# Four pairs of seven block products for the eight z projections, and an earlier round trip of the head rows

**Profile.** One profiled execution on the slowest core, in us unless ns is written; L12 is line 12 of the kernel. 1 busy time (PEld: TensorE's weight loads), 2 busy tenths in 40 slices (PEclk: granted clock), 3 DMA queues, 4 the chain that ended last, 5 costly groups with the idle time before them and its releaser, 6 DMA issues. The chain is left out here.

```text
span 575.7 us, 13023 instructions
## 1 busy us (share of the span) xinstructions
PE 537.8 (93%) x5284; PEld 409.5 (71%) x5284; DVE 276.5 (48%) x803; ACT 152.8 (27%) x408; POOL 135.6 (24%) x218
## 2 busy tenths in 40 slices
PE   7999999999999999999999999999999959699974
PEld 6899999877788776779899888656455535265432
DVE  2767668782532626335766244534524231405045
ACT  3258465316851012133200123210111101010105
POOL 6587677013020081033224132000000000000001
PEclk9999999999999999999999999999998989889998
DMA  9735444657984154745387898899999999999992
GB/s 275 220 112 158 129 160 148 211 174 276 313 233 161 12 159 163 221 142 151 109 274 299 350 425 299 344 408 422 397 422 420 421 418 421 422 418 420 405 374 93
DMA packets 81229, 158.02 MB, mean 274 GB/s; under 512 B 11166, under 2 KB 65067, under 8 KB 68979
## 3 DMA queue, kind: packets, MB, share of 16 engines
q1 hardware_dynamic: 78604, 153.69, 72.8%
q10 hardware_dynamic: 2567, 3.51, 2.0%
HBM read 149.40 MB, written 7.96 MB: 273 GB/s over the span
## 5 line engine op out<-in xcount | busy, mean ns | idle before, releaser
L1426 PE MATMUL ps<-arena 128*128 128x288 f32 x480 | 122.6, 410 | 0.9 <-DVE arena L2341 0.7
L1426 PEld LDWEIGHTS ps<-arena 128*128 128x128 f32 x480 | 89.4, 190 | 26.5 <-issue 2.3
L2090 PE MATMUL ps<-arena 128*32 128x256 f32 x1024 | 64.7, 411 | 15.2 <-DMA arena<-in_w_up_dram 13.6
L1433 PE MATMUL ps<-arena 128*128 128x144 f32 x616 | 78.3, 287 | 0.0
L1433 PEld LDWEIGHTS ps<-arena 128*128 128x128 f32 x616 | 76.3, 190 | 2.4 <-issue 1.9
L2090 PEld LDWEIGHTS ps<-arena 128*32 128x32 f32 x1024 | 37.8, 118 | 40.1 <-issue 24.6
L906 POOL TENSOR_TENSOR arena<-arena 128x512 f32<-128x512 f32 x2 | 2.5, 1274 | 207.2 <-ACT arena L1339 207.2
L2366 DVE SCALAR_TENSOR_TENSOR ps<-arena,ps 128x312 f32<-128x312 f32 x72 | 39.1, 544 | 2.2 <-ACT ps L1026 0.9
L1379 PE MATMUL ps<-arena 128*128 128x128 f32 (+7 forms) x162 | 26.7, 284 | 7.4 <-DVE arena L3052 5.1
L2005 PE MATMUL ps<-arena 128*128 128x128 f32 x256 | 32.3, 279 | 0.7 <-DVE arena L3030 0.6
L2005 PEld LDWEIGHTS ps<-arena 128*128 128x128 f32 x256 | 29.8, 192 | 3.6 <-issue 2.5
(11 more groups left out here) (438 smaller groups left out, 807.9 us busy)
## 6 DMA issues: line engine op xcount, KB each, us to landing
arena<-in_w_gate_dram SPq DMA_DIRECT2D x32, 1024.0 KB, 12.9
arena<-in_w_up_dram SPq DMA_DIRECT2D x32, 1024.0 KB, 16.6
arena<-in_w_down_dram SPq DMA_DIRECT2D x28, 1024.0 KB, 17.0
arena<-in_w_in_dram SPq DMA_DIRECT2D x26, 1024.0 KB, 5.7
out_dram<-arena SPq DMA_DIRECT2D x9, 512.0 KB, 7.2
arena<-in_w_branch_delta_dram SPq DMA_DIRECT2D x4, 1024.0 KB, 5.8
arena<-in_w_out_dram SPq DMA_DIRECT2D x4, 1024.0 KB, 5.2
arena<-in_state_delta_dram SPq DMA_DIRECT2D x7, 512.0 KB, 8.5
```

The costliest lines, as they stand in the source:

```text
L1426: last = mm(ps[n % 2][:, 0:T], w[:, k, P * (n % 2):P * (n % 2) + P], hT[:, k, :], start=(k == 0), stop=(k == KD - 1))
L1433: last = mm(to[:, 0:HT], left[:, k, :], right[:, k, :], start=(first and k == 0), stop=(k == HK - 1), skip_group_check=True)
L2090: last = mm(to[CAP * e:CAP * e + CAP, 0:FE], xgT[:, k, CAP * e:CAP * e + CAP], w[e][:, k, :], start=(k == 0), stop=(k == KD - 1))
```

**Old kernel.**

- median of 3 runs: 578.21 us (578.18 to 578.73)
- the profiled execution's own time: 577.42 us
- its span, mean granted TensorE clock: 575.7 us, 0.982
- PE, DVE, ACT, POOL busy, share of the span: 93%, 48%, 27%, 24%
- DMA over the span: 158.02 MB, mean 274 GB/s

**Task.**

```python
h = rmsnorm(x, norm1_w)
proj = jnp.einsum('btd,de->bte', h, w_in)
u_pool, u_qkv, b_raw, a_raw, z, gate_pool, gate_delta = jnp.split(proj, SPLITS, axis=-1)
y_pool, pool_buf_new = pool_mix(u_pool, pool_buf, pos0, w_pool, pool_scale)
qkv, conv_buf_new = causal_conv(u_qkv, conv_buf, w_conv)
...
o, s_new = gated_delta_chunked(q, k, v, g, beta, s0, chunk)
o = rmsnorm(o, o_norm_w) * jax.nn.silu(z.reshape(B, T, N_HEADS, HEAD_DV).astype(f32))
...
merged = jax.nn.sigmoid(gate_pool) * branch_pool + jax.nn.sigmoid(gate_delta) * branch_delta
x = x + jnp.einsum('btd,de->bte', merged, w_out)
x = x + hier_moe(rmsnorm(x, norm2_w), w_router_group, b_router_group, w_router_expert,
                 b_router_expert, w_gate, w_up, w_down)
```

**Patch.** The z pairs become items 14 to 17 of `FAST`: four calls of `fast_pair`, with banks 3 and 4 for the last two products of each, the pool mixes inside and behind the first and two heads' `prep` in each other one. The sums of weights take slots 4 and 5, so the ring has four slots until item 17. The z chunks are left raw and get their Silu later, in three pieces, among the gate evacuations. The rows of head h+1 are added (`prep_rows`) ahead of head h+1's preparation. `head_rows` goes ahead of `store_conv`. Below is the diff with one line of context.

```diff
...
-FAST = range(1, NQKV // 2)
+QKV_FAST, Z_FAST = range(1, NQKV // 2), range(N_Z // 2, N_GATE // 2)
+FAST = (*QKV_FAST, *Z_FAST)
 SQUARES_AT = (2, 4, 7, 8)
...
 SUM2, SUM4, SUM7, SUM5, SUM6 = range(1, 6)
-SLOT_OF = [i % 4 if i < NQKV // 2 else i % RA for i in range(A_ITEMS)]
+SLOT_OF = [i % 4 if i < Z_FAST.stop else (2, 3, 0, 1, 4, 5)[i % RA] if i < Z_FAST.stop + RA else i % RA for i in range(A_ITEMS)]
...
 LEAD_GATES = 9
-Z_AHEAD = 2
+Z_SILU_AT = {4: slice(0, 3), 6: slice(3, 6), 8: slice(6, H)}
 LATE_GATES = range(N_GATE + LEAD_GATES, N_PROJ)
...
 STORE_AT = (IN_ITEMS + BP_ITEMS + 1, IN_ITEMS + BP_ITEMS + 3)
-MIX_BANK = (7, 4)
-CONV_AT = NQKV // 2 + RA
-ROWS_AT = NQKV // 2 + RA
-DIAG_AT = (N_GATE + 2) // 2 + RA - 1
+MIX_BANK = (7, 5)
+CONV_AT = NQKV // 2 + 4
+ROWS_AT = NQKV // 2 + 4
+DIAG_AT = N_GATE // 2 + RA - 1
...
         parts = zT.rearrange("p c t -> p (c t)")[:, 0:6 * HT].rearrange("p (j u t) -> p j u t", j=2, u=3)
+        zparts = gT.rearrange("p c t -> p (c t)")[:, 0:6 * HT].rearrange("p (j u t) -> p j u t", j=2, u=3)
+
+        def pair_parts(i):
+            return (zparts if i in Z_FAST else parts)[:, i % 2]
+
+        def pair_banks(i):
+            return (ps[3], ps[4]) if i in Z_FAST else (ps[4], ps[5])
...
                     sp.dma_start(new_pool_sample[0, :, 0:PBUF - TD, :], cache_pool[0, :, TD:PBUF, :]).then_inc(S["out_dma"], 16)
-                if i == RA + 15:
+                if i == RA + 13:
                     sp.wait_ge(S["memsets"], 1)
                     sp.dma_start(x_image, X[:, 0:2 * H * TILE]).then_inc(S["diag"], 16)
+                if i == ROWS_AT:
+                    head_rows()
                 if i == CONV_AT:
...
                     store_pool()
-                if i == ROWS_AT:
-                    head_rows()
                 if i - CONV_AT in (2, 3):
...
                 pool.wait_ge(ring_in[SLOT_OF[i]], 16 * loads_in(SLOT_OF[i], i + 1))
-                if i - 2 in FAST:
-                    pool.wait_ge(S["proj"], product(i - 2, P4))
+                before = [j for j in FAST if j < i and sums_slot(j) == sums_slot(i)]
+                if before:
+                    pool.wait_ge(S["proj"], product(before[-1], P4))
                 nc.gpsimd.tensor_tensor(s1, a21, a22, ALU.add).then_inc(S["pads"], 1)
...
             old_columns(1)
-            for i in FAST:
+            for i in QKV_FAST:
                 raw_copy(2 * i - 2)
...
                 raw_copy(2 * i - 1)
-                if i + 1 in FAST:
+                if i + 1 in QKV_FAST:
                     sum_weights(i + 1)
...
                     pcT[:, g, :].rearrange("p (b r) -> p b r", b=BD)).then_inc(S["e_cache"], 1)
+                if g % 2 == 1:
+                    sum_weights(Z_FAST[g // 2])
...
+            sum_weights(Z_FAST[2])
             pool.wait_ge(S["conv"], NQKV)
...
             nc.gpsimd.memset(XT, 0.0).then_inc(S["memsets"], 1)
+            sum_weights(Z_FAST[3])
             pool.wait_ge(S["diag"], 16)
...
                         nc.scalar.activation(C[n % 2][:, 0:TS], src[:, TP:T], ACT.Copy).then_inc(S["proj_free"], 1)
-                elif n < N_GATE:
-                    nc.scalar.activation(zT[:, n - N_Z, :], src[:, 0:T], ACT.Silu).then_inc(S["proj_free"], 1)
                 else:
...
                 act.wait_ge(S["proj"], product(i, P1))
-                nc.scalar.activation(parts[:, i % 2, 0], ps[0][:, 0:HT], ACT.Copy).then_inc(S["proj_free"], 1)
+                nc.scalar.activation(pair_parts(i)[:, 0], ps[0][:, 0:HT], ACT.Copy).then_inc(S["proj_free"], 1)
...
+
+            def z_first_tokens(i):
+
+                act.wait_ge(S["proj"], product(i, P2))
+                nc.scalar.activation(zT[:, 2 * i - N_Z, 0:HT], ps[0][:, 0:HT], ACT.Copy).then_inc(S["proj_free"], 1)
+
+            def z_silu(chunks):
+
+                act.wait_ge(S["proj_free"], free[N_GATE - 1])
+                nc.scalar.activation(zT[:, chunks, :], zT[:, chunks, :], ACT.Silu).then_inc(S["wp_ev"], 1)
...
             evac(1)
-            for i in FAST:
+            for i in QKV_FAST:
                 tap(2 * i - 2)
...
             nc.scalar.activation(stage[0:TS, 512:1024], ps[6][0:TS, :], ACT.Copy).then_inc(S["newp_ev"], 1)
-            for n in range(Z_AHEAD):
-                evac(N_Z + n)
-                pool_rows(2 * n)
-                pool_rows(2 * n + 1)
-            for h in range(H):
+            first_product(Z_FAST[0])
+            pool_rows(0)
+            pool_rows(1)
+            z_first_tokens(Z_FAST[0])
+            pool_rows(2)
+            pool_rows(3)
+            for i in Z_FAST[1:]:
+                h = 2 * (i - Z_FAST[1])
+                first_product(i)
                 rows_exp(h)
-                if h == 1:
+                z_first_tokens(i)
+                rows_exp(h + 1)
+                if h == 0:
                     act.wait_ge(S["decdve"], 1)
                     nc.scalar.activation(Dq, Dq, ACT.Exp).then_inc(S["dec_act"], 1)
-                evac(N_Z + Z_AHEAD + h)
-            evac(N_Z + Z_AHEAD + H)
+            rows_exp(H - 2)
+            act.wait_ge(S["sums"], added(Z_FAST[-1], SUM6))
+            evac(N_GATE)
+            rows_exp(H - 1)
+            evac(N_GATE + 1)
+            evac(N_GATE + 2)
             for n in range(N_GATE + 3, N_GATE + LEAD_GATES):
                 evac(n)
+                if n - N_GATE in Z_SILU_AT:
+                    z_silu(Z_SILU_AT[n - N_GATE])
...
+                third, fourth = pair_banks(i)
                 w = slots[SLOT_OF[i]].rearrange("p (k n) -> p k n", k=KD)
...
                 block_product(ps[1], s2, t2_)
-                if i != FAST[0]:
+                if i - 1 in FAST:
                     pe.wait_ge(S["sums"], added(i - 1, SUM5))
+                elif i == FAST[0]:
+                    pe.wait_ge(S["small_ev"], 4)
                 else:
-                    pe.wait_ge(S["small_ev"], 4)
-                block_product(ps[4], s1, t1_)
+                    pe.wait_ge(S["silu"], 3 * NQKV)
+                block_product(third, s1, t1_)
                 between()
                 pe.wait_ge(S["pads"], weights_summed(i, 3))
-                if i != FAST[0]:
+                if i - 1 in FAST:
                     pe.wait_ge(S["sums"], added(i - 1, SUM6))
-                block_product(ps[5], s3, t3_)
+                block_product(fourth, s3, t3_)
                 pe.wait_ge(S["proj_free"], free[2 * i])
...
                 pe.wait_ge(S["sums"], added(i, SUM4))
-                block_product(ps[4], s4, b22, first=False)
+                block_product(third, s4, b22, first=False)
                 pe.wait_ge(S["sums"], added(i, SUM7))
-                block_product(ps[5], a22, t4_, first=False)
+                block_product(fourth, a22, t4_, first=False)
...
-            for i in FAST:
+            for i in QKV_FAST:
                 fast_pair(i, {1: scalars, 2: scalars_back, 6: decay_sums, 9: squares_back}.get(i, nothing))
...
                     pe.wait_ge(S["misc_in"], 16 * 5)
+                if g == 1:
+                    pe.wait_ge(S["row_ev"], 1)
                 if g >= 2:
...
                 pe.wait_ge(S["by_token"], 1)
-                pe.wait_ge(S["sums"], added(FAST[-1], SUM6))
+                pe.wait_ge(S["sums"], added(QKV_FAST[-1], SUM6))
                 for c in range(2):
...
             new_pool(NG - 1)
-            for n in range(Z_AHEAD):
-                proj(N_Z + n)
-                pool_mix(2 * n)
-                pool_mix(2 * n + 1)
+
+            def first_mixes():
+                pool_mix(0)
+                pool_mix(1)
+
+            fast_pair(Z_FAST[0], first_mixes)
+            pool_mix(2)
+            pool_mix(3)
...
-            pe.wait_ge(S["silu"], 3 * NQKV)
-            for h in range(H):
-                proj(N_Z + Z_AHEAD + h)
-                prep(h)
+            def sample_step(h):
                 if h == 0:
...
                     sample_flips()
-            proj(N_Z + Z_AHEAD + H)
+
+            for i in Z_FAST[1:]:
+                h = 2 * (i - Z_FAST[1])
+                fast_pair(i, lambda: prep(h))
+                sample_step(h)
+                prep(h + 1)
+                sample_step(h + 1)
+            for n in range(2):
+                proj(N_GATE + n)
+                prep(H - 2 + n)
+            proj(N_GATE + 2)
             state_products(1)
...
             def add_u2(i):
-                p1, u2, u4 = [parts[:, i % 2, j] for j in range(3)]
+                p1, u2, u4 = [pair_parts(i)[:, j] for j in range(3)]
                 dve.wait_ge(S["proj_free"], free[2 * i])
...
             def add_u4(i):
-                p1, u2, u4 = [parts[:, i % 2, j] for j in range(3)]
+                p1, u2, u4 = [pair_parts(i)[:, j] for j in range(3)]
                 dve.wait_ge(S["proj"], product(i, P5))
                 dve.wait_ge(S["sums"], added(i, SUM2))
-                V.tensor_tensor(u4, u2, ps[4][:, 0:HT], ALU.add).then_inc(S["sums"], 1)
```

(73 more changed lines are left out.)

**Estimate beforehand.** The prediction took TensorE to bound the kernel where the change acts. Its terms, -3.0 + 5.8 + 0.8 + 0.5 = +4.1 us, less a part for unseen slack, gave 581.6 us, within 576.5 to 583.6.

**After the run.** Run time went up by 1.6%.

The change made the kernel slower: 587.65 us (median of 5 runs, 586.01 to 588.28) against 578.18 us for the kernel before (5 runs beside them); the ratio is 1.0162, 95% interval 1.0143 to 1.0181. The profiled execution took 588.28 us with a span of 586.6 us and a mean granted TensorE clock of 0.973.

What follows compares the result with a forecast made beforehand.

Steps and rivals of the forecast that it cites:

- the direction: Whole kernel: slower, at a chance of 0.70, against 0.10 for within 0.2% and 0.20 for faster by over 0.2%.
- Block products save 3.0 us: TensorE's z stage: a pair of chunks goes from 7.9 to 7.1 us, and four pairs save 3.0 us.
- The wait exists, and where: First z pair: TensorE waits from about 130.2 us at the fifth product, until ScalarE empties the first product's bank.
- The size of the wait: First z pair: first product's bank empty near 136.0 us, TensorE waiting from about 130.2, so 5.8 us lost.
- the price of the round trip: Head rows moved ahead of the convolution stores: 2.5 us, moving ScalarE's release from 132.1 to about 134.7 us.
- VectorE in the later pairs: Later z pairs: VectorE adds sums and prepares heads in turn, for which 0.5 us was allowed.
- The 0.8 us for the seventh sum of the first pair: VectorE's copies for the sample rows stand before the seventh sum and may cost 0.8 us more.
- The sum: Whole change: -3.0 + 5.8 + 0.8 + 0.5 = +4.1 us.
- the shift reached the end: After the z stage: what follows is tied to TensorE's position, expert loads too, so the shift should reach the end.
- 0.7 us off the forecast sum for slack downstream: After the z stage: a part, 0.7 us, taken off the +4.1 us for slack that couldn't be seen.

**Why the prediction had the direction right and the size wrong.**

The prediction was 581.6 us, 576.5 to 583.6; the kernel takes 587.65.

**The main cause, as measured.** In the changed kernel each pair of z chunks is made by seven block products. TensorE stands 9.07 us ahead of the fifth product of the first pair, and then runs 24 matmul instructions at half of its clock, 6.13 us instead of 3.1. It waits for ScalarE to empty the bank of the first product, and ScalarE stands in program order behind a wait for 18 stores that the change starts 5.8 us later. With that wait moved behind work that TensorE needs first, and the transfers as they were, the 9.07 us wait and the half clock were gone and 587.65 us became 579.26. The stores start later because SyncE makes the head rows' round trip (decay rows written to memory and read back) ahead of them; with only that round trip put back behind the stores the kernel took 580.74 us.

**Block products save 3.0 us: right, where nothing hinders them.** With both the wait moved and GpSimd's sums made small, the stretch from the first z matmul to the diagonal blocks took 85.0 us against 87.6 before, and the kernel 574.76 us, 0.9959 of the time before (its z products are numerically wrong, so this is a measurement and no kernel to use). In the changed kernel the saving is there too, under larger losses: TensorE was busy for 87.8 us of the stretch, and without the 3.0 us of half clock that is 84.8 against 87.6 before.

**The wait exists, and where: right.** TensorE was forecast at the fifth product at 130.2 us and the trace has its last matmul before it end at 130.15.

**The size of the wait: wrong, 5.8 us forecast and 9.07 measured.** The step that failed is the price of the round trip. I took 2.5 us, its length behind the stores, where the DMA engines had little else (DMA share 0.13 from 130.58 to 132.28 in the kernel before). Moved, it comes right behind a 1 MB weight load (DMA share 0.67), and SyncE stood 5.1 us (116.47 to 121.56) for a store of a few rows; the round trip held the queue for 6.0 us in all, and the stores start at 122.42 instead of 116.60. Issued ahead of that load instead, the same store was in memory after 1.4 us (114.79 to 116.23), TensorE's wait fell to 6.06 us and the kernel took 584.56 us.

**The clock: left out, 3.0 us.** No term stood for it. TensorE at a granted clock of 1.00 went idle at 130.15, and worked at 0.50 from 139.23 to about 145. With matmuls whose results nobody reads put into the wait, the clock stayed at 1.00 and the kernel took 585.03 us, 2.6 us less, although the fifth product started no sooner (14.0 us after the first z matmul, against 14.1). The Trainium skill, page "TensorE: Matmul & The Clock Gate", section "Part 1: The HAM clock gate", says that the throttled clock of 1.2 GHz is the default and that activity lifts it to 2.4 GHz. The trace agrees, with a granted clock of 0.50 from 139 to 145 us, behind the wait, and of 0.97 from 145 to 151 us.

**VectorE in the later pairs: 0.5 us forecast, 1.3 measured** (0.53 and 0.73 us in the third pair). The 0.8 us for the seventh sum of the first pair didn't show in the changed kernel, where TensorE was at half of its clock in that time; with the clock kept up 0.45 us of it was seen. With ScalarE's wait moved, the cause is GpSimd more than VectorE's load or its order: a pooling addition of 0.60 us took 0.96 on the mean of four, some of them beside GpSimd's sums of weights, and in a kernel with another order on VectorE, which took 585.68 us, small copies of 0.17 us lasted up to 3.46 us. With the wait of ScalarE moved alone, TensorE waited 3.0 us for VectorE; with the sums cut to 8 of 128 columns none was left, and the time went from 579.26 us (1.0032 of the kernel before, measured beside it) to 574.76 (0.9959). The Trainium skill, page "SBUF — State Buffer", section "SBUF: two separate sides", says that VectorE and GpSimd share one pair of ports as an exclusive lock, which a VectorE instruction in a two-port mode takes, and one with two SBUF inputs against a GpSimd instruction that reads SBUF, and that the loser blocks for the other's whole instruction. The traces agree: a sum with one operand in PSUM kept its 0.30 us beside GpSimd's sums, four pooling additions took 2.48 us, 0.62 each, with a GpSimd memset beside the first of them, and the delayed copies ended with a GpSimd instruction, the one of 3.46 us after four of them.

**The sum.** 9.07 + 3.0 + 1.3 - 3.0 = 10.4 us, and the trace has 10.5 us more between the first z matmul and the diagonal blocks. Measured were 9.5 us between the medians and 10.9 between the profiled spans, so the shift reached the end, as forecast. I had taken 0.7 us off the forecast sum for slack downstream; the traces show none. The direction was right for the reason given, a wait longer than the saving. With the round trip at its measured price and nothing else changed, my sum would have been 9.07 + 0.8 + 0.5 - 3.0 = +7.4 us; the rest is the clock.

**What to carry to other kernels.**

Before a plain product is turned into one that reuses a bank earlier, look up what its first evacuation waits for in program order, the waits of unrelated work ahead of it too. A round trip through memory moved within a queue has the price of its new neighbours, not of its old ones, and an idle stretch of TensorE of several microseconds is paid again in the matmuls behind it. Sums handed to an idle GpSimd aren't free where VectorE is on the path: look at the duration of VectorE's own instructions beside them.

**What the runs showed of the hardware.**

- After an idle stretch of 3.10 us TensorE needed 4.88 us, after 9.07 us 6.13 us, for 24 instructions that take 3.1 us at full clock. Matmuls whose results nobody reads, put into the wait, kept the granted clock at 1.00.
- The small store of the head rows was in memory 1.4 us after its issue with no load ahead of it, 1.7 us behind the 18 stores of rows, and 5.1 us right behind a 1 MB load on the same queue.
- Copies of 32 rows on VectorE, 0.17 us alone, lasted 1.13 to 1.20 us beside GpSimd additions of 1.26 us, and one 3.46 us, across smaller GpSimd additions and a memset of 1.79 us. I had not expected a memset, which reads nothing, to hold a copy up; four additions of two SBUF operands, the first beside such a memset, took 2.48 us, no longer than alone.
